# A mixer's first two input projections computed together, and its gate products moved to the end of each step

## The chip, the cores and the metric

The kernel runs on the 8 cores of one Trainium2 chip. Each core computes 64 of the 512 tokens of the output and reads all weights by itself; nothing is exchanged between cores. The metric is the device time in microseconds of the slowest core. TensorE is called PE, VectorE DVE, ScalarE ACT, GpSimd POOL, and SP is the engine that issues most loads.

## What is computed

A decoder layer in float32, with one sequence of 512 tokens of width 2048:

```python
proj = x @ w_in + b_in
xr, gr, ca, cg, g_rnn, g_conf = split(proj)          # 2048 columns each
xr = causal_dwconv(xr, width 4)
h = rg_lru(xr)       # gates r, i = sigmoid(block products of xr, 16 blocks of 128); then a scan over the tokens
y_rnn = (h * gelu(gr)) @ w_rnn_out
c = causal_dwconv(ca * sigmoid(cg), width 31)
y_conf = silu(layer_norm(c)) @ w_conf_out + b_conf_out
mix = (sigmoid(g_rnn) * y_rnn + sigmoid(g_conf) * y_conf) @ w_mix_out
x = layer_norm(a * x + mix)
x = layer_norm(a * x + cross_attention(x, mem))       # q, k, v, o of 2048 x 2048
x = layer_norm(a * x + peer(x))                       # 128 experts of 16384 per token, rows of u and v gathered
```

## The kernel before

**Stages.** The mixer comes first, in 16 steps (`for c in range(KC)`, L499 on PE), then the output product of the mixer, cross-attention, and the expert stage. Only the mixer's 16 steps are touched.

**A step.** The recurrence needs all tokens before a core's own, so each core computes `xr` for 512 tokens. Step c does block c of 128 of the 2048 features. Its projection `xr(c)` is 16 products of 128 x 128 by 128 x 512, each as three products of a split into a high and a low part (L460 to L462), 48 in all, in two halves of 24. `w_hi` is made by ACT (`w_his`, L775), `w_lo` by DVE (`w_los`, L1006), both of the projection of the next step, one step ahead; the two halves have one buffer each, so the next weights' high part waits for the half of the projection that reads the buffer (`xr_half`). x is split in the same way at the start, in four pieces (`x_hi`, `x_lo`). The result goes to PSUM bank 0 (`xr_bank`). DVE reads it with mask and bias into `lru_padded` (`lru_first`, L1036), ACT and DVE do the width-4 convolution, its result is split too, and PE multiplies it with the block's two gate matrices (`lru_gates`, L465, six products). ACT and DVE then compute the recurrence (`lru_second`) with one scan over the tokens.

**The other work of a step.** Beside this each step consumes a list of weight tiles of 1 MB from `SLOTS` (L109 to L120): `cg0`, `ca0`, `cg1`, `ca1` (tiles of the conformer's window, `window_tile`, L421), then `gr`, `grnn`, `gconf`, `rnn`, `cfo` (`square_tile`, L411). The sixteen steps have 3, 7, 8, 9, 8, 9, 9, 9, 9, 9, 6, 4, 5, 5, 5, 4 tiles; three `rnn` tiles follow. The gate products of a step stand in the middle of its list: behind half of its tiles (L516). DVE fills its time in steps 3 to 9 with the 62 taps of the width-31 convolution; all but three of a step's taps stand before `lru_second` in its order, and three within it.

**Loads.** SP issues all tiles in one order (`load_order`, L131) into a ring of seven buffers; before a load it waits until the tile seven places earlier is used up, and everything behind waits with it. A buffer that held `xr` weights is free when `w_lo` is made, one of x when its low part and a copy of its last columns are. The weights of `xr(c + 1)` stand third in the list of step c. After the last projection six more buffers open. ACT issues the bias rows of the window (`load_row`, twelve small transfers for a pair of rows, 0.77 MB) before step 0's work and again in step 3, in front of `w_his`. Three other orders matter: in step 3 and step 6 DVE computes the window's gate (`window_gate`, L1011) ahead of `lru_first`; in step 10 it sums the conformer's statistics ahead of `lru_first(11)`; in step 11 it normalizes between `w_los` and `lru_second`, and PE's `cfo` tiles of step 12 wait for the result, `conf_out` (L1210).

## Time and profile before

| | |
|---|---|
| Median of 3 runs (1166.56 to 1188.69) | 1167.9 us |
| The profiled execution's own time | 1165.4 us |
| Its span (core 7, the slowest; the others from 1156.1) | 1163.6 us |
| PE busy in the span | 946.5 us, 81% |
| DVE busy | 518.0 us, 45% |
| ACT busy | 212.4 us, 18% |
| Moved by DMA, mean rate | 376.26 MB, 323 GB/s |
| The chain that ended last | DMA 40%, PE 37%, DVE 12% |

Times are from the span's start. The span is that of the slowest of the 8 cores. A PE instruction's duration contains its pipeline, so a run of products is measured best from start to start. In a timeline, the number in brackets is the idle time of the engine before the instruction and what ended it; several equal instructions in a row are merged and their count stands behind x.

### The profile page before, as it was taken

The numbers are of one execution on the slowest core, as the hardware profiler recorded it, in microseconds if no ns is written. First come the engines' busy times: TensorE is split into PE (matmuls) and PEld (weight loads), VectorE is DVE, ScalarE is ACT, GpSimd is POOL, SyncE is SP. The second block draws the span as 40 slices with busy tenths as digits, with TensorE's granted clock in tenths as the row PEclk, the third lists the DMA queues.
The fourth block names the chain that finished last, engine by engine and source line by source line (L and its number), as shares of the span: only waits on it lengthen the run. The fifth ranks groups of instructions, "written<-read, shape, count | busy, mean of one in ns | idle before, by whom it ended". The sixth has DMA issues, their size and how long they took to land.

```text
span 1163.6 us, 11506 instructions; the slowest of 8 cores (1156.1 to 1163.6 us)
## 1 busy us (share of the span) xinstructions
PE 946.5 (81%) x4712; PEld 448.6 (39%) x4712; DVE 518.0 (45%) x899; ACT 212.4 (18%) x285; POOL 129.3 (11%) x148
## 2 busy tenths in 40 slices
PE   4799999999889999898679996825999768666665
PEld 3455455555445556333126531712434322111111
DVE  4334478778774743401001000489999870000001
ACT  4334133433234553300001100110000000000000
POOL 1000000000000000000000010042334322322310
PEclk9999999999999999898999999766555658999999
DMA  9998799999999989999999999899999999999996
GB/s 261 314 320 276 240 327 330 335 331 333 339 323 348 311 291 311 321 349 345 335 347 340 335 342 339 271 324 345 344 320 347 344 326 343 345 331 340 346 327 239
DMA packets 54852, 376.26 MB, mean 323 GB/s; under 512 B 6392, under 2 KB 7032, under 8 KB 10000
## 3 DMA queue, kind: packets, MB, share of 16 engines
...
HBM read 373.94 MB, written 0.52 MB: 322 GB/s over the span
## 4 chain that ended last, share of the span: by engine, by line
DMA 40%; PE 37%; DVE 12%; issue 7%; ACT 3%; ACTq 1%; SPq 0%; POOL 0%; DVEq 0%; POOLq 0%
DMA ring<-d_peer_v,expert_rows 16%; PE psum L417 8%; DMA ring<-d_peer_u,expert_rows 6%; PE psum L460 4%; PE psum L461 4%; PE psum L462 4%; PE psum L430 4%; DMA ring<-d_cg 3%; DMA ring<-d_k 3%; DMA ring<-d_xo 3%; DMA ring<-d_q 3%; DMA ring<-d_mix 2%; PE psum L646 2%; DVE work L1407 2%; DMA ring<-d_rnn 2%
## 5 line engine op out<-in xcount | busy, mean ns | idle before, releaser
L767 PE MATMUL psum<-ring,act_spread 128*64 128x512 f32 x512 | 124.7, 612 | 64.5 <-DMA ring<-d_peer_v,expert_rows 64.5
L750 PE MATMUL psum<-x_rows,pick_row 128*128 128x512 f32 x256 | 140.9, 681 | 22.6 <-DVE work L1407 22.2
L1407 DVE SCALAR_TENSOR_TENSOR work<-ring,psum 128x1024 f32<-128x1024 f32 x128 | 148.0, 1218 | 13.1 <-DMA ring<-d_peer_u,expert_rows 11.5
L460 PE MATMUL psum<-x_hi,w_hi 128*128 128x512 f32 x256 | 103.1, 403 | 16.0 <-DVE w_lo L1008 14.1
L417 PE MATMUL psum<-ring,work 128*64 128x512 f32 x384 | 92.8, 622 | 25.4 <-DMA ring<-d_xo 10.7
L1246 DVE SCALAR_TENSOR_TENSOR residual<-residual,psum 128x1024 f32<-128x1024 f32 x3 | 3.7, 1221 | 244.8 <-PE psum L767 194.3
L461 PE MATMUL psum<-x_lo,w_hi 128*128 128x512 f32 x256 | 101.1, 395 | 0.0
L462 PE MATMUL psum<-x_hi,w_lo 128*128 128x512 f32 x256 | 101.0, 395 | 0.0
L750 PEld LDWEIGHTS psum<-x_rows,pick_row 128*128 128x128 f32 x256 | 62.4, 301 | 100.0 <-DVE work L1407 98.4
L417 PE MATMUL psum<-ring,x_window 128*64 128x512 f32 x384 | 87.5, 598 | 10.1 <-DMA ring<-d_gconf 6.3
L767 PEld LDWEIGHTS psum<-ring,act_spread 128*64 128x64 f32 x512 | 32.2, 138 | 157.5 <-DMA ring<-d_peer_v,expert_rows 109.0
L405 POOL DMA_INDIRECT ring<-d_peer_u,expert_rows x64 | 60.6, 946 | 172.0 <-DVE work L1407 95.1
L386 POOL MEMSET act_spread<- 128x4096 f32 x1 | 3.5, 3512 | 658.7 <-DVE work L1109 658.7
L405 POOL DMA_INDIRECT ring<-d_peer_v,expert_rows x64 | 59.9, 936 | 137.9 <-PE psum L767 105.3
L430 PE MATMUL psum<-ring,x_window 128*32 128x512 f32 x512 | 67.9, 602 | 5.5 <-DMA ring<-d_cg 5.4
L460 PEld LDWEIGHTS psum<-x_hi,w_hi 128*128 128x128 f32 x256 | 49.0, 191 | 37.8 <-DVE w_lo L1008 14.1
L417 PEld LDWEIGHTS psum<-ring,work 128*64 128x64 f32 x384 | 27.3, 142 | 86.4 <-issue 41.8
L462 PEld LDWEIGHTS psum<-x_hi,w_lo 128*128 128x128 f32 x256 | 48.8, 191 | 10.6
L461 PEld LDWEIGHTS psum<-x_lo,w_hi 128*128 128x128 f32 x256 | 48.9, 191 | 9.7
L1036 DVE SCALAR_TENSOR_TENSOR lru_padded<-psum,vec,mask 128x512 f32<-128x512 f32 x16 | 12.0, 750 | 90.0 <-PE psum L462 88.3
L912 ACT ACTIVATE work<-residual,stat 128x1024 f32<-128x1024 f32 x3 | 3.5, 1151 | 256.6 <-DVE stat L1230 256.6
L417 PEld LDWEIGHTS psum<-ring,x_window 128*64 128x64 f32 x384 | 26.2, 136 | 62.5 <-issue 45.9
...
## 6 DMA issues: line engine op xcount, KB each, us to landing
...
```

Source lines behind the costliest of these rows:

```text
L405: pool.indirect_dma_start(ring[g % SLOTS_ALL][:, :], None, dram["peer_u" if g < OWN else "peer_v"], bass.IndirectOffsetOnAxis(ap=rows[:, t ...
L417: ins = pe.matmul(psum[k * OWN:(k + 1) * OWN, 2 * p + b, :], lhs_k, tile(t)[:, k * w + b * BANK:k * w + (b + 1) * BANK], start=first, stop ...
L430: pe.matmul(win_own[t[0][:2]][to:to + HALO, :], own, tile(t)[:, r * HALF + b * BANK:r * HALF + (b + 1) * BANK], start=k == 0, stop=k == KC ...
L460: pe.matmul(xr_bank, wh, xh, start=kk == 0, stop=False)
L461: pe.matmul(xr_bank, wh, xl, start=False, stop=False)
L462: ins = pe.matmul(xr_bank, wl, xh, start=False, stop=kk == KC - 1)
L646: ins = pe.matmul(psum[k * OWN:(k + 1) * OWN, g, :], pm_t[:, g * D + c * P + k * OWN:g * D + c * P + (k + 1) * OWN], tile(t)[:, q * HALF + ...
L750: ins = pe.matmul(psum[:, 2 + 2 * (i % 3) + b, :], pick[:, t * QUAD:(t + PARTS) * QUAD], x_rows[:, k * HALF + b * BANK:k * HALF + (b + 1) ...
L767: ins = pe.matmul(psum[k * OWN:(k + 1) * OWN, b, :], spread[:, n * OWN:(n + 1) * OWN], ring[g % SLOTS_ALL][:, k * HALF + b * BANK:k * HALF ...
L1036: dve.scalar_tensor_tensor(xp[:, RNN_K - 1:], xr_bank, col("b_xr", c), mask[:, :], ALU.add, ALU.mult).then_inc(V.sem, V.mark(f"xp{c}"))
L1246: dve.scalar_tensor_tensor(xres[:, :], xres[:, :], ALPHA, pair(p), ALU.mult, ALU.add, accum_out=stat[:, 0:1]).then_inc(V.sem, V.mark(f"{na ...
L1407: dve.scalar_tensor_tensor(junk[k][:, :], ring[t % SLOTS_ALL][:, k * HALF:(k + 1) * HALF], 1.0, pair(1 + i % 3), ALU.mult, ALU.mult, accum ...
```

## The change

- `xr(0)` and `xr(1)` are computed together while x arrives: per piece of x, a quarter of each. The weights of `xr(1)` get split buffers of their own, which lie over the work and residual tiles that are used later; the result goes to PSUM bank 6. The load order begins with xr(0), x piece 0, xr(1), x pieces 1, 2, 3. Step 1 has no projection of its own.
- The gate products of steps 0 to 14 are issued behind the last tile of the step, directly ahead of the next projection. In step 15 they stay behind its second tile. The two small statistics products of steps 10 and 11 move behind the fourth and the second tile.
- The bias rows of the first window are loaded at the start of step 1, behind the end of `xr(1)`, and the small load `consts` is issued behind the third window tile.

```diff
--- before.py
+++ after.py
@@ -130,11 +130,11 @@
 
 def load_order():
 
-    order = [("xw", 0), ("xr", 0), ("xw", 1), ("xw", 2), ("xw", 3)]
+    order = [("xr", 0), ("xw", 0), ("xr", 1), ("xw", 1), ("xw", 2), ("xw", 3)]
     for c, tiles in enumerate(SLOTS):
         for i, t in enumerate(tiles):
             order.append(t)
-            if i == 1 and c + 1 < KC:
+            if i == 1 and 1 < c + 1 < KC and c:
                 order.append(("xr", c + 1))
     return order + REST, LATER
 
@@ -169,6 +169,8 @@
         stat = sb("stat", [P, 8])
         soft = sb("softmax", [P, 8])
         ring = [sb(f"ring{i}", [P, D]) for i in range(RING)]
+        with ExitStack() as early:
+            w1_hi, w1_lo = (sb(f"w_first_{n}", [P, D], F32R, early) for n in ("hi", "lo"))
         tm = [sb(f"work{i}", [P, HALF]) for i in range(3)]
         xres = sb("residual", [P, HALF])
         cwin = sb("conf_window", [P, KC * WIN])
@@ -243,7 +245,13 @@
         win_halo = {"cg": psum[:, 1, 0:M], "ca": psum[:, 1, M:2 * M]}
 
 
-        xr_bank = psum[:, 0, :]
+        xr_bank = [psum[:, 6 if c == 1 else 0, :] for c in range(KC)]
+
+        def halves_of(c, s):
+
+            if c == 1:
+                return w1_hi[:, s * HALF:(s + 1) * HALF], w1_lo[:, s * HALF:(s + 1) * HALF]
+            return w_hi[s][:, :], w_lo[s][:, :]
 
 
         KEY_BANKS = (0, 1, 6, 0)
@@ -343,7 +351,7 @@
                         sp.dma_start(vec[:, :], dram["vecs"]).then_inc(vec_in, 16)
                         sp.dma_start(mask[:, :], dram["mask"].to_broadcast([P, SEQ])).then_inc(mask_in, 16)
                         sp.dma_start(gw[:, :], dram["gates_w"][0]).then_inc(gw_in, 16)
-                    if t == ("xr", 1):
+                    if t == ("cg0", 2):
                         sp.dma_start(consts[:, :], dram["consts"]).then_inc(const_in, 16)
                     if t == ("rnn", KC - 1):
 
@@ -446,21 +454,24 @@
                                            src[:, j * P:(j + 1) * P], square[IDENT])
                     ins.then_inc(E.sem, E.mark(f"T_{name}"))
 
-                def xr(c, s):
-
-                    if c:
+                def xr(c, part):
+
+                    half, k0 = part // 2, part % 2 * HK // 2
+                    if c < 2:
+                        pe.wait_ge(x_lo_made, part + 1)
+                    elif part == 0:
                         pe.wait_ge(V.sem, V.at(f"xp{c - 1}"))
-                    pe.wait_ge(w_lo_made, 2 * c + s + 1)
-                    for k in range(HK):
-                        kk = s * HK + k
-                        if c == 0 and k % 4 == 0:
-                            pe.wait_ge(x_lo_made, kk // 4 + 1)
-                        wh, wl = w_hi[s][:, k * P:(k + 1) * P], w_lo[s][:, k * P:(k + 1) * P]
+                    pe.wait_ge(w_lo_made, 2 * c + half + 1)
+                    hi, lo = halves_of(c, half)
+                    for k in range(k0, k0 + HK // 2):
+                        kk = half * HK + k
+                        wh, wl = hi[:, k * P:(k + 1) * P], lo[:, k * P:(k + 1) * P]
                         xh, xl = x_hi[:, kk * SEQ:(kk + 1) * SEQ], x_lo[:, kk * SEQ:(kk + 1) * SEQ]
-                        pe.matmul(xr_bank, wh, xh, start=kk == 0, stop=False)
-                        pe.matmul(xr_bank, wh, xl, start=False, stop=False)
-                        ins = pe.matmul(xr_bank, wl, xh, start=False, stop=kk == KC - 1)
-                    ins.then_inc(xr_half, 1)
+                        pe.matmul(xr_bank[c], wh, xh, start=kk == 0, stop=False)
+                        pe.matmul(xr_bank[c], wh, xl, start=False, stop=False)
+                        ins = pe.matmul(xr_bank[c], wl, xh, start=False, stop=kk == KC - 1)
+                    if part % 2:
+                        ins.then_inc(xr_half, 1)
 
                 def lru_gates(c):
                     pe.wait_ge(V.sem, V.at(f"gw_lo{c}"))
@@ -497,12 +508,14 @@
 
 
                 for c in range(KC):
-                    xr(c, 0)
-                    xr(c, 1)
                     if c == 0:
+                        for part in range(4):
+                            xr(0, part)
+                            xr(1, part)
                         pe.wait_ge(x96_made, 4)
-                    if c == 11:
-                        conf_stat(1)
+                    elif c > 1:
+                        for part in range(4):
+                            xr(c, part)
                     for i, t in enumerate(SLOTS[c]):
                         if c == 3 and i == 2:
                             pe.wait_ge(const_in, 16)
@@ -513,10 +526,12 @@
                             pe.wait_ge(A.sem, A.at("gr_tm"))
                             pe.wait_ge(V.sem, V.at("gr_tm"))
                             transposes("gr", xres, 3)
-                        if i == (len(SLOTS[c]) + 1) // 2:
+                        if c == KC - 1 and i == 2:
                             lru_gates(c)
-                            if c == 10:
-                                conf_stat(0)
+                        if c == 10 and i == 4:
+                            conf_stat(0)
+                        if c == 11 and i == 2:
+                            conf_stat(1)
                         n, k = t
                         if n in ("cg0", "ca0", "cg1", "ca1"):
                             if t == ("cg1", 0):
@@ -535,6 +550,8 @@
                             if n == "gconf":
                                 pe.wait_ge(V.sem, V.at("gr_bias"))
                             square_tile(3, xown(k), t, k == 0, k == KC - 1)
+                    if c + 1 < KC:
+                        lru_gates(c)
                 for t in REST:
                     lru_out(t[1])
                 pe.wait_ge(V.sem, V.at("merged"))
@@ -774,10 +791,10 @@
             def _(act):
                 def w_his(c, s):
                     in_ring(act, ("xr", c))
-                    if c:
+                    if c > 1:
 
                         act.wait_ge(xr_half, 2 * c + s - 1)
-                    act.activation(w_hi[s][:, :], tile(("xr", c))[:, s * HALF:(s + 1) * HALF], ACT.Copy)\
+                    act.activation(halves_of(c, s)[0], tile(("xr", c))[:, s * HALF:(s + 1) * HALF], ACT.Copy)\
                        .then_inc(w_hi_made, 1)
 
                 def window_tanh(k):
@@ -842,11 +859,11 @@
                        .then_inc(A.sem, A.mark(name))
 
                 for q in range(4):
+                    if q < 2:
+                        w_his(q, 0)
+                        w_his(q, 1)
                     in_ring(act, ("xw", q))
                     act.activation(x_hi[:, q * D:(q + 1) * D], tile(("xw", q))[:, :], ACT.Copy).then_inc(x_hi_made, 1)
-                    if q == 0:
-                        for s in range(2):
-                            w_his(0, s)
 
                 act.wait_ge(V.sem, V.at("sp_abs"))
                 act.activation(sp[0], sp[1], ACT.Exp, scale=-1.0).then_inc(A.sem, A.mark("sp_exp"))
@@ -854,7 +871,8 @@
                 act.activation(sp[3], sp[2], ACT.Ln).then_inc(A.sem, A.mark("sp_ln"))
                 act.wait_ge(vec_in, 16)
                 for c in range(KC):
-                    if c == 0:
+                    if c == 1:
+                        act.wait_ge(xr_half, 4)
                         load_row(act, "b_cg0", xres)
                         load_row(act, "b_ca0", gfm)
                     if c in (3, 6):
@@ -877,7 +895,7 @@
                         act.wait_ge(V.sem, V.at("ca0"))
                         load_row(act, "b_cg1", xres)
                         load_row(act, "b_ca1", gfm)
-                    if c + 1 < KC:
+                    if 0 < c < KC - 1:
                         w_his(c + 1, 0)
                         w_his(c + 1, 1)
                     if c == 7:
@@ -1005,8 +1023,8 @@
 
                 def w_los(c, s):
                     dve.wait_ge(w_hi_made, 2 * c + s + 1)
-                    dve.tensor_tensor(w_lo[s][:, :], tile(("xr", c))[:, s * HALF:(s + 1) * HALF],
-                                      w_hi[s][:, :].bitcast(F32), ALU.subtract).then_inc(w_lo_made, 1)
+                    hi, lo = halves_of(c, s)
+                    dve.tensor_tensor(lo, tile(("xr", c))[:, s * HALF:(s + 1) * HALF], hi.bitcast(F32), ALU.subtract).then_inc(w_lo_made, 1)
 
                 def window_gate(k):
 
@@ -1028,12 +1046,12 @@
 
                 def lru_first(c):
 
-                    dve.wait_ge(xr_half, 2 * c + 2)
+                    dve.wait_ge(xr_half, 3 if c == 0 else 2 * c + 2)
                     if c:
                         dve.wait_ge(V.sem, V.at(f"conv{c - 1}_3"))
                     else:
                         dve.wait_ge(G.sem, G.at("pad"))
-                    dve.scalar_tensor_tensor(xp[:, RNN_K - 1:], xr_bank, col("b_xr", c), mask[:, :],
+                    dve.scalar_tensor_tensor(xp[:, RNN_K - 1:], xr_bank[c], col("b_xr", c), mask[:, :],
                                              ALU.add, ALU.mult).then_inc(V.sem, V.mark(f"xp{c}"))
 
                 def lru_conv(c):
@@ -1112,12 +1130,12 @@
                     ins.then_inc(V.sem, V.mark(name))
 
                 for q in range(4):
+                    if q < 2:
+                        w_los(q, 0)
+                        w_los(q, 1)
                     dve.wait_ge(x_hi_made, q + 1)
                     dve.tensor_tensor(x_lo[:, q * D:(q + 1) * D], tile(("xw", q))[:, :],
                                       x_hi[:, q * D:(q + 1) * D].bitcast(F32), ALU.subtract).then_inc(x_lo_made, 1)
-                    if q == 0:
-                        for s in range(2):
-                            w_los(0, s)
 
                 dve.wait_ge(vec_in, 16)
                 lam = vec[:, COLS["lam"]:COLS["lam"] + KC]
@@ -1167,7 +1185,7 @@
                            .then_inc(V.sem, V.mark("conf_sum1"))
                     lru_first(c)
                     lru_conv(c)
-                    if c + 1 < KC:
+                    if 0 < c < KC - 1:
                         w_los(c + 1, 0)
                         w_los(c + 1, 1)
                     if c == 11:
```

## Rows read from the trace of the kernel before

**Rows 1.** page, section 4: shares of the chain that ended last, by engine
```profile
DMA 40%; PE 37%; DVE 12%; issue 7%; ACT 3%; ACTq 1%; SPq 0%; POOL 0%; DVEq 0%; POOLq 0%
```

**Rows 2.** stretches, core 7: length, busy PE PEld DVE ACT POOL, PEclk, DMA share, GB/s
```profile
46.00:48.00 2.00, 2.00 (x19) 0.49 (x12) 1.64 (x2) 0.29 (x1) 0.00 (x0) 0.50 0.93 334
62.00:90.00 28.00, 28.00 (x256) 15.80 (x247) 9.28 (x13) 8.95 (x11) 0.00 (x0) 1.00 0.98 317
90.00:96.00 6.00, 6.00 (x72) 2.53 (x74) 3.34 (x6) 1.79 (x4) 0.00 (x0) 1.00 0.29 105
400.00:460.00 60.00, 59.16 (x259) 33.62 (x256) 31.37 (x42) 30.36 (x39) 0.00 (x0) 1.00 0.87 284
480.00:600.00 120.00, 94.50 (x404) 33.09 (x398) 15.70 (x20) 6.55 (x10) 0.00 (x0) 0.93 0.99 342
```

**Rows 3.** timeline of PE, core 7, start: start, us, engine, line, work, count [idle before]
```profile
44.24 1.06 PE L430 MATMUL psum<-ring,x_window 128*32 128x512 f32 x8 [4.01 <-DMA ring<-d_cg]
...
48.58 0.53 PE L460 MATMUL psum<-x_hi,w_hi 128*128 128x512 f32 x1
```

**Rows 4.** timelines of ACT and DVE, core 7, the conversions of the last pieces of x
```profile
21.59 1.91 ACT L846 ACTIVATE x_hi<-ring 128x2048 fp32r<-128x2048 f32 x1 [0.52 <-DMA ring<-d_xw]
...
21.10 4.80 DVE L1116 TENSOR_TENSOR x_lo<-ring,x_hi 128x2048 fp32r<-128x2048 f32 x2 [2.50 <-ACT x_hi L846]
```

**Rows 5.** timeline of PE, core 7, where steps 1, 2 and 4 begin
```profile
59.71 1.06 PE L430 MATMUL psum<-ring,x_window 128*32 128x512 f32 x8
...
79.62 0.50 PE L460 MATMUL psum<-x_hi,w_hi 128*128 128x512 f32 x1
...
146.00 1.07 PE L430 MATMUL psum<-ring,x_window 128*32 128x512 f32 x8 [1.43 <-DMA ring<-d_cg]
...
148.72 0.50 PE L460 MATMUL psum<-x_hi,w_hi 128*128 128x512 f32 x1
```

**Rows 6.** timelines of DVE, ACT's queue and SP's queue, core 7, step 3
```profile
122.86 0.75 DVE L1036 SCALAR_TENSOR_TENSOR lru_padded<-psum,vec,mask 128x512 f32<-128x512 f32 x1 [9.55 <-PE psum L462]
...
136.72 2.36 DVE L1008 TENSOR_TENSOR w_lo<-ring,w_hi 128x1024 fp32r<-128x1024 f32 x2 [8.42 <-ACT w_hi L780]
...
131.49 4.03 ACTq L312 DMA_DIRECT2D work<-d_rows  x6
...
139.11 1.28 SPq L338 DMA_DIRECT2D ring<-d_cg  x3
```

**Rows 7.** timeline of PE, core 7, steps 10 to 12
```profile
364.76 1.94 PE L417 MATMUL psum<-ring,h_own 128*64 128x512 f32 x8 [1.45 <-DMA ring<-d_rnn]
...
383.40 0.47 PE L472 MATMUL psum<-lru_conv_hi,lru_gates_hi 128*128 128x512 f32 x1 [1.82 <-DVE lru_conv_lo L1053]
...
384.96 3.65 PE L417 MATMUL psum<-ring,h_own 128*64 128x512 f32 x16
...
405.33 0.47 PE L472 MATMUL psum<-lru_conv_hi,lru_gates_hi 128*128 128x512 f32 x1 [0.29 <-DVE lru_conv_lo L1053]
```

**Rows 8.** timeline of DVE, core 7, steps 9 to 11
```profile
332.66 0.69 DVE L1080 SCALAR_TENSOR_TENSOR lru_la<-lru_la,mask 128x512 f32<-128x512 f32 x1
...
340.81 0.23 DVE L1101 SCALAR_TENSOR_TENSOR h_own<-lru_la,work 128x64 f32<-128x64 f32 x1
...
361.99 0.69 DVE L1080 SCALAR_TENSOR_TENSOR lru_la<-lru_la,mask 128x512 f32<-128x512 f32 x1 [1.54 <-ACT lru_la L825]
...
371.38 1.99 DVE L1166 TENSOR_REDUCE conf_stats<-conv 128x64 f32<-128x1024 f32 x1 [1.13 <-ACT conv L906]
377.87 0.75 DVE L1036 SCALAR_TENSOR_TENSOR lru_padded<-psum,vec,mask 128x512 f32<-128x512 f32 x1 [4.51 <-PE psum L462]
...
398.66 1.22 DVE L1210 SCALAR_TENSOR_TENSOR conv<-conv 128x1024 f32<-128x1024 f32 x1
```

**Rows 9.** timelines of DVE, its first read of xr(15): core 0, then core 7
```profile
457.15 0.75 DVE L1036 SCALAR_TENSOR_TENSOR lru_padded<-psum,vec,mask 128x512 f32<-128x512 f32 x1 [6.38 <-PE psum L462]
...
465.53 0.75 DVE L1036 SCALAR_TENSOR_TENSOR lru_padded<-psum,vec,mask 128x512 f32<-128x512 f32 x1 [6.42 <-PE psum L462]
```

## The prediction

> **What bounds the kernel now.** I read the page first. The chain that ended last is 40% DMA and 37% TensorE [rows 1]: neither alone sets the time, and each stage has to be read by itself. The stretches say which is which [rows 2]. From 480 us on, DMA is 0.99 busy at 342 GB/s while PE waits for tiles. Before that, in the mixer (its 16 steps end near 466 us), both are nearly full, and they take turns: DMA is 0.29 busy at 90 to 96 us and 0.87 at 400 to 460 us, where PE has no idle time worth naming. There the ring of seven tiles is full and DMA can start nothing until PE gives a slot back. So the question is how much earlier the last projection of the mixer, xr(15), ends. What then follows is a serial DMA-bound rest. How much of a shift at that point reaches the end can be read between two cores of the same execution: VectorE takes xr(15) at 457.15 us on core 0 and at 465.53 us on core 7 [rows 9]; their spans are 1156.1 and 1163.6 us. 8.4 us there are 7.5 us at the end: a factor of 0.9.
>
> The timeline of the start [rows 3] shows the hole that the change aims at. After the first projection and two window tiles, the third window tile arrives only at 44.24, after 4.01 us of idle PE. Then xr(1) starts at 48.58 and the tiles of step 1 at 59.71 [rows 5]: 11.1 us of pure PE time in which a full queue of tiles lands.
>
> **The start, new.** The six first transfers are xr(0), piece 0, xr(1), pieces 1 to 3. The fourth piece is now the sixth tile instead of the fifth; it was converted from 21.59 us on [rows 4], so now from 21.6 + 3.1 = 24.7 (a tile of 1.05 MB at 342 GB/s [rows 2]). ScalarE takes 1.9 for it, VectorE 2.4 more [rows 4]: 29.0. Two projections are 2 x 11.1 = 22.2 us of PE [rows 3, 5], a quarter of each per piece, 5.5 us. The last pair of quarters could start at 29.0, but the third piece comes a tile earlier, near 26, and its pair of 11.1 us, with what is left of the second pair in front of it, keeps PE until about 29 + 5.5; so both end near 40 to 45, and I take 40 because the window tiles that follow wait for DMA anyway. Two window tiles, which are there, and the third, which is too by then, are 7 tiles' share of rows 5: step 1 (seven tiles and a gate product) is 79.62 - 59.71 = 19.9 us, a gate product is 384.96 - 383.40 = 1.56 us [rows 7], so a tile is 2.6. Step 0 ends at 40 + 7.8 + 1.6 = 49.4, instead of 59.7 as the point where step 1's tiles may begin. For PE alone xr(2) would begin at 49.4 + 19.9 = 69.3.
>
> But those tiles must have landed. DMA ran dry at 90 + 0.29 x 6 = 91.7 us [rows 2], when all 24 tiles that the ring allowed were there. The seventeenth, the last of step 1, is seven tiles and one 0.26 MB load of gate weights earlier, at the 317 GB/s of that stretch: 91.7 - 7.6/0.317 = 67.7 us. The same bytes precede it in both kernels: the bias rows (0.77 MB, issued by ScalarE) only move from the x loads into step 1. So xr(2) begins at 67.7 + 2.6 + 1.6 = 71.9 instead of 79.62: **7.7 us**, not 11.1. ScalarE's twelve issues of those rows stand in front of xr(2)'s conversion. Six cost 4.03 us [rows 6], so 8.1. Behind step 0's gates at 49.4 stand the first recurrence on ScalarE (I put 5 us, an estimate under the 8.4 of one on VectorE with taps [rows 8]), those issues, and then what step 3 shows from the projection to the low part less its own issues, 16.2 - 8.1 = 8.1 [rows 6]: 70.6, just in front of 71.9. I take nothing for it; late by 5, with a recurrence twice as long, would be the other end.
>
> **Step 3.** In step 3 the slot of xr(4) comes free only when VectorE has made its low part: first read of the projection at 122.86, twelve ScalarE issues, w_lo from 136.72 for 2.36, and SP's next issue at 139.11 [rows 6], 16.2 us behind the projection. SP issues in order, so all later loads stand behind it. The tile lands 6.9 us after the issue, at 146.00, with PE waiting 1.43 us [rows 5]. The chain is untouched by the change and moves with the projection, 7.7 us, and DMA with it. PE though has had no gate product in the middle of the step; it comes to the tile earlier, waits longer, and pays tile and gates behind it: 2.6 + 1.6 instead of 2.7. Cost 1.5 us; PE's lead is 6.2, DMA's 7.7.
>
> **Steps 4 to 10.** From 160 to 365 us DMA and PE are both full; DMA's lead lies between 6.2 (PE, which gives the slots back) and 7.7. I take 7. VectorE's taps run before each recurrence and fill the time up to a later gate product, so the recurrence, 332.66 to 340.81 + 0.23 with three taps, 8.4 us [rows 8], fits beside the next projection's 11.1. Its start waits for a ScalarE pass over 512 columns behind the gates: I put 0.8 us, between 0.5, a quarter of the 1.91 that one over 2048 takes [rows 4], and that whole. The last DMA-bound tile is the one at 364.76 [rows 7]; it comes at 357.8. Behind it now stand its own 1.85 and the gates' 1.56: xr(11) begins at 361.2 instead of 366.6. Lead 5.4.
>
> **Steps 11 to 15.** Before, PE waited 1.82 us for the gates' input in step 11 and 0.29 in steps 12, 13 and 14 (one row stands for three) [rows 7]. At a step's end, four or five tiles of 1.8 us cover the 5.5 us that the input takes; these waits go. What is late next is VectorE: the recurrence of step 10 ran from 361.99 to the end of the statistics' sum at 371.38 + 1.99, 11.4 us [rows 8]. It now starts 0.8 behind the gates, at 362.0, and ends at 373.4, 1.1 behind xr(11)'s end. From there to the conformer's output is one VectorE and ScalarE chain, 377.87 to 398.66 + 1.22, 22.0 us [rows 8], and the four cfo tiles wait for it: 395.4, then 4 x 1.82 and gates, so xr(13) begins at 404.3. Before: 405.33 + 1.56 + 3.65 = 410.5 [rows 7]. Lead 6.2; with 0.29 twice, 6.8 at xr(15)'s end. Step 15 keeps its order.
>
> **Sum.** 6.8 x 0.9 = 6.1 us. The profiled execution took 1165.4 us (span 1163.6 and 1.8 around it) and would take 1159.3. The median shown is 1167.9, 2.5 above it, so the forecast stands at 1167.9 - 6 = **1162 us**. The `consts` load, one transfer of 0.33 MB, moves on SP's queue by two issues and is not read until step 3: nothing. SBUF for the second weight pair lies over work and residual tiles that nobody needs yet, PSUM bank 6 is unused then; both at nothing, covered by the wait of the row loads for xr(1).
>
> **Rivals.** (1) *The whole projection is won.* If tile 17 lands early enough, 11.1 is kept, and the waits of 1.82 + 3 x 0.29 go too: 13.8 x 0.9 = 12.4, 1155.5 us. For: DMA has holes (0.29, 0.87). Against: the landing time above, and the chain in step 3. (2) *It is given back.* A gate product behind a tile that PE waits for costs 1.5 us, as in steps 3 and 10; if DMA cannot run ahead in steps 7, 8 and 9 either, three more: (6.8 - 4.5) x 0.9 = 2.1, 1166 us. (3) *Slower, by the clock in step 1.* The tile at 44.24, after 4.01 us of idle, took until 48.58, 4.3 us instead of 2.6 [rows 3], with a granted clock of 0.50 at 46 to 48 us [rows 2], its lower level of 1.2 GHz. Now all seven tiles of step 1 may come one by one. If each ran so, step 1's tiles end at 49.4 + 30.4, xr(2) begins at 81.4, 1.8 late, and with the 0.9 that the rest gives back (7.7 to 6.8) the end is 2.4 later: 1170 us. Break-even is at 4.0 us per tile ((79.6 - 0.9 - 51.0) / 7). Against it: waits of 1.43 and 1.45 us [rows 5, 7] left the next tile at full speed (2.7 and 1.9 us), and the gaps here would be some 0.6 us.
> The Trainium skill, TensorE: Matmul & The Clock Gate, "HAM oscillation — how this bites in real kernels", describes that: where the work per tile is shorter than the wait for the next, the clock is throttled anew at every tile. By that rule the time would be that of rival 3; by the rows on the short waits it stays at the forecast.
>
> **How the numbers follow.** Forecast 0.60 (its own range 1158 to 1165), rival 1 0.13, rival 2 0.17, rival 3 0.07, others 0.03. Range 1155 to 1169: it holds rivals 1 and 2 and the most part of the other end for the late conversion. A measurement of this kernel tells about 2%, 23 us, from no change, and no case reaches that; 0.03 each way is left for what I have not seen.
>
> **What would show it.** xr(2) starting near 72 with PE waiting for cg and ca tiles before it, at clock 1.00 (69: rival 1; 81: rival 3); no dry DMA near 92 us; SP still held by w_lo in step 3 and a PE wait of about 3.5 us behind it; VectorE's first read of xr(11) coming one us after PE ends it; no wait for gate inputs but in step 15; VectorE's read of xr(15) near 458.7 on the slowest core. I am wrong if DMA lands tile 17 at another time, if w_lo of step 2 or 7 stops SP, or if the rest does not follow the shift.

## The result and the profile after

The changed kernel took **1183.9 us** in the median (1182.0 to 1225.1, four runs), against 1178.3 for the kernel before (1166.6 to 1193.7, the three runs shown and one more). The ratio is 1.0137, interval 1.0113 to 1.0162; it is taken over the executions in which neither die (cores 0 to 3, cores 4 to 7) as a whole was longer at a lower granted clock, so an execution with one such pair of cores on each die can still be in it. So it went slower by 1.4%, and 1183.9 is far outside my range of 1155 to 1169. The profiled execution took 1182.04 us.

The first view shows such pairs: the span and mean granted clock of each core, changed kernel:

```profile
core 0: 1146.7 us, clock 0.901
core 1: 1155.2 us, clock 0.902
core 2: 1180.2 us, clock 0.881
core 3: 1172.2 us, clock 0.860
core 4: 1179.6 us, clock 0.870
core 5: 1170.6 us, clock 0.874
core 6: 1150.4 us, clock 0.895
core 7: 1158.9 us, clock 0.893
```

Four cores, 0, 1, 6 and 7, are *shorter*, each by 4.7 to 9.4 us, than the same core of the kernel before (1156.1, 1162.9, 1156.3 and 1163.6); four, 2 to 5, are 12 to 34 us longer than those four. The metric is the slowest core, so the four long ones are the result. In each of the five executions recorded for the changed kernel two pairs of neighbouring cores were long and two were not: 2-3 and 4-5 in four of them, 0-1 and 2-3 in the fifth.

The page of core 2, its granted clock in forty slices of 29.5 us, and the chain's shares, which answer to [rows 1]:

```profile
PEclk9998888889999999987888899867898557899998
...
PE 40%; DMA 39%; DVE 10%; issue 8%; ACT 3%; ACTq 1%; SPq 0%; POOL 0%; DVEq 0%; POOLq 0%
```

PE and DMA have merely changed places in the chain; nothing there tells of 17 us. The clock row does: six slices of 8 in the mixer. The stretches tell its height (columns: stretch and length, busy PE, PEld, DVE, ACT, POOL, PEclk, DMA share, GB/s), first core 2 of the profile before, then core 2 and core 7 of the changed kernel:

```profile
100.00:240.00 140.00, 140.00 (x981) 73.99 (x974) 101.16 (x146) 48.12 (x64) 0.00 (x0) 1.00 0.94 316
```

```profile
100.00:240.00 140.00, 138.47 (x864) 74.46 (x856) 83.37 (x120) 39.30 (x51) 0.00 (x0) 0.81 0.81 272
...
400.00:460.00 60.00, 58.73 (x260) 36.71 (x258) 34.88 (x46) 30.22 (x39) 0.00 (x0) 1.00 0.87 303
...
556.00:671.00 115.00, 105.08 (x504) 45.58 (x502) 10.34 (x19) 11.17 (x19) 0.00 (x0) 0.81 1.00 338
```

```profile
62.00:90.00 28.00, 27.86 (x246) 15.84 (x238) 14.84 (x20) 14.01 (x17) 0.00 (x0) 1.00 0.95 287
90.00:96.00 6.00, 6.00 (x78) 2.28 (x68) 0.00 (x0) 0.00 (x0) 0.00 (x0) 1.00 0.98 341
...
100.00:240.00 140.00, 133.15 (x916) 72.07 (x916) 95.22 (x137) 44.76 (x60) 0.00 (x0) 0.98 0.94 307
```

Core 2 had a granted clock of **0.81** in these 140 us. The whole stretch runs from 93 to 253 us on cores 2 and 3 and from 89 to 250 us on cores 4 and 5. PE is 0.99 busy in it, hardly a wait opens, and DMA's share is 0.81 where core 7 has 0.94: PE had become the bound, at a clock that is neither of the two levels. One projection takes 12.8 us there instead of 11.0. The kernel before had PE just as busy on this core in the same 140 us, at 1.00. At 400 to 460 us core 2 is back at 1.00. Cores 2 and 3 were at 0.81 once more from 512 to 671 us, with a break near 550, where DMA is the bound (its share is 1.00 in the last line), and that cost them next to nothing: their mean span is 1176.2 us, that of cores 4 and 5, which had only the stretch in the mixer, 1175.1. Core 7 also shows what I had forecast: the dry DMA at 90 to 96 us [rows 2] is filled, 0.29 to 0.98.

VectorE's read of xr(15) gives the sum of the mixer, where [rows 9] had 457.15 on core 0 and 465.53 on core 7. Core 2 of the kernel before, then cores 0, 2 and 7 of the changed kernel:

```profile
456.29 0.75 DVE L1036 SCALAR_TENSOR_TENSOR lru_padded<-psum,vec,mask 128x512 f32<-128x512 f32 x1 [6.42 <-PE psum L462]
```

```profile
449.77 0.75 DVE L1054 SCALAR_TENSOR_TENSOR lru_padded<-psum,vec,mask 128x512 f32<-128x512 f32 x1 [3.32 <-PE psum L472]
...
481.00 0.75 DVE L1054 SCALAR_TENSOR_TENSOR lru_padded<-psum,vec,mask 128x512 f32<-128x512 f32 x1 [3.32 <-PE psum L472]
...
459.66 0.75 DVE L1054 SCALAR_TENSOR_TENSOR lru_padded<-psum,vec,mask 128x512 f32<-128x512 f32 x1 [3.31 <-PE psum L472]
```

On the cores that kept their clock it comes 7.4 and 5.9 us earlier (forecast 6.8 earlier, 458.7 on core 7). On core 2 it comes 24.7 us late.

Two things are therefore to be explained: the part of the work on an undisturbed core, where the change gained about what I said, and the stretch at 0.81, for which I had no term.

### The profile page after: what moved, and what is told of

The parts are those of the page before. It is cut to its first block, busy times and chain, and to the rows that moved or that the text cites. A ratio compares the mean times of both kernels' runs of the same rounds, so it can differ in the third digit from the quotient of the medians.

```text
span 1180.2 us, 11495 instructions; the slowest of 8 cores (1146.7 to 1180.2 us)
## 1 busy us (share of the span) xinstructions
PE 962.4 (82%) x4712; PEld 455.3 (39%) x4712; DVE 517.6 (44%) x899; ACT 212.5 (18%) x285; POOL 128.9 (11%) x148
## 4 chain that ended last, share of the span: by engine, by line
PE 40%; DMA 39%; DVE 10%; issue 8%; ACT 3%; ACTq 1%; SPq 0%; POOL 0%; DVEq 0%; POOLq 0%
DMA ring<-d_peer_v,expert_rows 16%; PE psum L425 10%; DMA ring<-d_peer_u,expert_rows 6%; PE psum L470 4%; PE psum L472 4%; PE psum L471 4%; PE psum L438 4%; DMA ring<-d_k 3%; DMA ring<-d_mix 3%; DMA ring<-d_q 2%; PE psum L663 2%; DMA ring<-d_xo 2%; DMA ring<-d_gconf 2%; PE psum L442 2%; DVE work L1425 2%
## 5 line engine op out<-in xcount | busy, mean ns | idle before, releaser
L767 PE MATMUL psum<-x_rows,pick_row 128*128 128x512 f32 x256 | 117.1, 559 | 51.1 <-DVE work L1425 50.9
L425 PE MATMUL psum<-ring,work 128*64 128x512 f32 x384 | 99.6, 672 | 11.2 <-DMA ring<-d_xo 4.7
L470 PE MATMUL psum<-x_hi,w_hi 128*128 128x512 f32 x240 | 97.1, 404 | 14.3 <-DVE x_lo L1137 14.3
L425 PE MATMUL psum<-ring,x_window 128*64 128x512 f32 x384 | 95.0, 644 | 10.7 <-DMA ring<-d_gconf 7.0
L471 PE MATMUL psum<-x_lo,w_hi 128*128 128x512 f32 x240 | 96.7, 403 | 0.0
L472 PE MATMUL psum<-x_hi,w_lo 128*128 128x512 f32 x240 | 96.7, 403 | 0.0
L767 PEld LDWEIGHTS psum<-x_rows,pick_row 128*128 128x128 f32 x256 | 49.6, 241 | 117.5 <-DVE work L1425 117.0
L438 PE MATMUL psum<-ring,x_window 128*32 128x512 f32 x512 | 75.8, 667 | 5.7 <-DMA ring<-d_cg 3.1
L425 PEld LDWEIGHTS psum<-ring,work 128*64 128x64 f32 x384 | 30.9, 151 | 74.4 <-issue 51.1
L1098 DVE SCALAR_TENSOR_TENSOR lru_la<-lru_la,mask 128x512 f32<-128x512 f32 x16 | 11.1, 693 | 90.8 <-ACT lru_la L842 90.8
```

The source lines that it names most:

```text
L425: ins = pe.matmul(psum[k * OWN:(k + 1) * OWN, 2 * p + b, :], lhs_k, tile(t)[:, k * w + b * BANK:k * w + (b + 1) * BANK], start=first, stop ...
L438: pe.matmul(win_own[t[0][:2]][to:to + HALO, :], own, tile(t)[:, r * HALF + b * BANK:r * HALF + (b + 1) * BANK], start=k == 0, stop=k == KC ...
L470: pe.matmul(xr_bank[c], wh, xh, start=kk == 0, stop=False)
L471: pe.matmul(xr_bank[c], wh, xl, start=False, stop=False)
L472: ins = pe.matmul(xr_bank[c], wl, xh, start=False, stop=kk == KC - 1)
L767: ins = pe.matmul(psum[:, 2 + 2 * (i % 3) + b, :], pick[:, t * QUAD:(t + PARTS) * QUAD], x_rows[:, k * HALF + b * BANK:k * HALF + (b + 1) ...
```

## The experiments

**What each theory is.** Theory A: the change itself brings the 0.81 stretches, because PE works more densely from 15 us on. Theory B: the chip hands them out, whatever the kernel. (The expectations of the first three sets of runs use other letters: there A is the unbroken run of gates and projection, B the joint start, and C the chip.) A third question ran beside them: where in the mixer the gain is made and lost.

To count, I take the four pairs of neighbouring cores (0-1, 2-3, 4-5, 6-7) of each execution, since both cores of a pair were at 0.81 together wherever a trace shows it. A pair counts as *held* when its mean span is 12 us or more above the level of the undisturbed pairs of that kernel, which is their mean without the few pairs that lie 7 to 12 us above it; these few count as neither. In the kept traces one such stretch, when it lay in the mixer as a whole, made its pair 19 to 27 us longer, but one that ran over the mixer's end only 13 (`rows_later`, cores 0 and 1), and one behind the mixer does not show in the span. So the count is one of stretches in the mixer, and its bound is sharp only for whole ones: in `rows_later` two pairs lie within half a us under it. Pairs of one execution are not independent either.

### First set of runs: the halves, the data, a repetition

All kernels of a set ran on one chip, which can be another one in another set. (Some expectations say "call" for a set.) `joint_only` has the joint start and leaves the gate products in the middle of the step (the two statistics products go back too, not shown):

```diff
-                        if c == KC - 1 and i == 2:
+                        if i == (len(SLOTS[c]) + 1) // 2:
                             lru_gates(c)
...
-                    if c + 1 < KC:
-                        lru_gates(c)
```

> The joint start alone, with the gate products back in the middle of each step. The changed kernel was throttled: cores 2 to 5 had a granted clock of 0.81 from about 90 to 252 us and ended 15 to 25 us behind cores 0, 1, 6, 7, which gained 5 to 9 us. Theory A (the longer unbroken run of split products, gates directly ahead of a projection, sets off the limit): no stretch at 0.81 here, all cores near 1150 to 1160, about 1160 us. Theory B (the joint start, with PE busy from 15 us on and no pause, sets it off): the same four cores at 0.81 from about 90 us, about 1182 us. Theory C (it has nothing to do with the change but with the chip or the hour): as many throttled cores in the runs of the kernel before.

`gates_only` is the kernel before with only the gate products moved (and the two statistics products with them, not shown):

```diff
-                        if i == (len(SLOTS[c]) + 1) // 2:
+                        if c == KC - 1 and i == 2:
                             lru_gates(c)
...
+                    if c + 1 < KC:
+                        lru_gates(c)
```

> The gate products at the end of each step alone, with the start of the kernel before. Theory A (the unbroken run of gates and projection sets off the limit): 0.81 on some cores for some 160 us, about 1180 us or more. Theory B (the joint start does): no stretch at 0.81; time within 3 us of the kernel before, since the 1.5 us that gates cost behind a late tile and the 2 to 3 us of gate waits that go nearly cancel. Theory C: like the kernel before, whatever that does.

`low_zero` is the changed kernel with low parts of the weights and of x that are zero:

```diff
-                    dve.tensor_tensor(lo, tile(("xr", c))[:, s * HALF:(s + 1) * HALF], hi.bitcast(F32), ALU.subtract).then_inc(w_lo_made, 1)
+                    dve.tensor_tensor(lo, hi.bitcast(F32), hi.bitcast(F32), ALU.subtract).then_inc(w_lo_made, 1)
...
-                    dve.tensor_tensor(x_lo[:, q * D:(q + 1) * D], tile(("xw", q))[:, :],
+                    dve.tensor_tensor(x_lo[:, q * D:(q + 1) * D], x_hi[:, q * D:(q + 1) * D].bitcast(F32),
```

> The changed kernel with the low parts of x and of the projection weights written as zeros (the high part less itself), so two of three products of each projection have a zero operand; same instructions, same waits, other data. It leaves the low parts out of the projection. If the 0.81 is a limit on what TensorE draws (theories A and B): no stretch at 0.81 in the mixer, all cores at 1.00 from 50 to 350 us, and the slowest core near 1159, so about 1160 us. If it is a matter of timing or of the chip (theory C): four cores at 0.81 from 90 us as in the changed kernel, about 1182 us.

`after_again` is the changed kernel, unaltered.

> The changed kernel unaltered, on the same chip and in the same rounds as the three others. If the throttling belongs to the change (theories A and B): again 0.81 on four cores from about 90 us for about 160 us, the slowest core 1180, ratio to the kernel before 1.010 to 1.018. If it belongs to the chip or the hour (theory C): other cores, other stretches or none, and a ratio between 0.994 and 1.018 that doesn't repeat.

| first set | median us | held pairs | undisturbed pairs, us |
|---|---|---|---|
| kernel before (7 runs) | 1209.9 | 24 of 28 | 1161.1 |
| joint_only (6) | 1220.9 | 23 of 24 | (one pair, 1155.7) |
| gates_only (6) | 1205.2 | 18 of 24 | 1159.6 |
| low_zero (5) | 1215.3 | 18 of 20 | 1150.3 |
| after_again (4) | 1208.8 | 14 of 16 | 1151.8 |

On this chip, at that time, the kernel *before* was held as much as the changed one, and its median went from 1168 to 1210 us. For the kernel before that is known from the spans and mean clocks of its executions alone; `gates_only`, which has the old start, has such a stretch in its trace, on core 6 from 54 to 216 us:

```profile
60.00:200.00 140.00, 140.00 (x1034) 70.06 (x1034) 66.41 (x93) 36.99 (x48) 0.00 (x0) 0.81 0.80 259
```

So 0.81 is not something that only the change brings. Zero low parts, which give two of the three products of each projection a zero operand, did not help; stretches of core 7 of `low_zero` (columns as above):

```profile
60.00:90.00 30.00, 30.00 (x218) 17.36 (x214) 13.05 (x18) 10.93 (x16) 0.00 (x0) 0.81 0.99 320
100.00:240.00 140.00, 140.00 (x888) 75.26 (x878) 84.02 (x121) 39.31 (x51) 0.00 (x0) 0.82 0.82 269
300.00:360.00 60.00, 59.15 (x225) 30.07 (x225) 42.29 (x59) 18.48 (x23) 0.00 (x0) 0.81 0.98 311
```

Here core 7 was held from 45 to 206 us, from 212 to 374 and from 385 to 524. With nearly everything held, this set could not tell the halves apart: the lower share of `gates_only` is three pairs against the kernel before, in six executions.

### Second set of runs: a repetition on another chip, a pause, and the row loads

`after_third` is the changed kernel, `gates_only_2` is `gates_only`, each unaltered.

> The changed kernel again, for counting. So far the granted clock fell to 0.81 for stretches of some 160 us, always on two neighbouring cores together, and a pair's time lies on levels about 22 us apart: before 1160, 1183, 1205; changed 1153, 1177, 1201. Theory B (the joint start makes such stretches more frequent): mean clock of all cores below that of the kernel before by 0.01 to 0.03, and the slowest core no faster than before, although its levels are 7 us lower. Theory C (the stretches come from the chip alone): equal mean clocks within 0.005, and then a time 5 to 8 us under the kernel before.

> The gate products at the step's end with the old start, again, for counting. Theory B: mean clock as in the kernel before within 0.01, time 0 to 5 us under it. Theory A (the unbroken run of gates and projection brings the stretches): mean clock below the kernel before like the changed kernel. Theory C: no difference in clocks between any two of these kernels.

`pause_at_2` makes PE wait ahead of xr(2) until the recurrence of step 1 is done, so that PE stands idle once between 70 and 82 us:

```diff
                     elif c > 1:
+                        if c == 2:
+                            pe.wait_ge(V.sem, V.at("own1"))
```

> The changed kernel with a pause of TensorE ahead of xr(2): it waits there for the end of the recurrence of step 1, some 7.5 us, so that from step 2 on it runs at the time of day of the kernel before. Theory B in the form that what was done since the start sets off the limit by 90 us: as few stretches as the kernel before, mean clock equal to it within 0.01, unthrottled cores at the kernel before's 1160. In the form that the start's own burst (22 us of split products without pause from 16 us on) sets it off: as many stretches as the changed kernel. Theory C: the same clocks as all others.

`rows_later` moves ScalarE's twelve row loads of step 3 behind `w_his`, so that they no longer hold up `w_lo` and with it SP:

```diff
+                    if 0 < c < KC - 1:
+                        w_his(c + 1, 0)
+                        w_his(c + 1, 1)
                     if c == 3:
...
-                    if 0 < c < KC - 1:
-                        w_his(c + 1, 0)
-                        w_his(c + 1, 1)
```

> The changed kernel with ScalarE's twelve bias row loads of step 3 behind the conversion of xr(4)'s weights instead of ahead of it. In the changed kernel SP stood until 131 us on core 7 for that conversion, PE then waited 5.6 us for the next tile and ran it at half clock. If that chain costs what I read from it, unthrottled cores gain 5 to 8 us on the changed kernel at the end (levels 1146, 1169, 1193) and PE waits under 1 us in step 3; if DMA or VectorE is the bound right behind it, under 2 us. What the limit does is left open: PE is denser here, so by theory B not fewer stretches.

| second set | median us | held pairs | undisturbed pairs, us |
|---|---|---|---|
| kernel before (11 runs) | 1194.6 | 20 of 44 | 1159.2 |
| after_third (6) | 1191.1 | 13 of 24 | 1151.3 |
| gates_only_2 (6) | 1188.2 | 8 of 24 | 1159.7 |
| pause_at_2 (6) | 1197.3 | 10 of 24 | 1161.3 |
| rows_later (6) | 1194.3 | 16 of 24 | 1155.0 |

The pause is there, in the waits of PE on core 7 of `pause_at_2` (waited in total, times, longest):

```profile
PE psum L470 <- DVE h_own L1118: 7.6, 1, 7.6
```

In the same execution cores 2 and 3 had been at 0.81 since 46 us and stayed in that stretch until 206 us, but for a lower clock at the pause itself, and were in the next from 220 to 381 us; cores 4 and 5, with the pause behind them, came into one at 168 us. So the pause neither ended nor prevented one, and it cost more than the whole change had won: undisturbed pairs at 1161.3 instead of 1151.3, where the kernel before has 1159.2. The shares of held pairs in this set, 0.33 to 0.67, spread as wide between variants as between kernels with and without the joint start. Neither `after_third` nor `gates_only_2` has a share that differs from that of the kernel before by more than such counts can bear. The median of `after_third` is 3.5 us below it, where 5 to 8 had been expected if the chip decides.

`rows_later` did what it was made for. In `after_third` xr(4) begins at 145.1 us in the mean of the eight cores, here at 142.1. SP's queue on core 7 issued the load of the next `xr` weights, behind the slot that `w_lo` frees, at 131.81 us in `after_third` and at 127.45 in `rows_later` (first line, then the others):

```profile
131.81 1.96 SPq L346 DMA_DIRECT2D ring<-d_xr  x1
```

```profile
118.73 7.09 SPq L346 DMA_DIRECT2D ring<-d_cg  x4
127.45 0.33 SPq L346 DMA_DIRECT2D ring<-d_xr  x1
130.03 8.07 SPq L346 DMA_DIRECT2D ring<-d_ca  x4
```

Held cores lie in both means, so I compare the two cores that neither trace shows held in the mixer. On core 6 xr(4) begins at 137.6 against 139.1 us, xr(9) at 298.0 against 297.7, and the lead of 1.5 us is gone. On core 7 it is 139.1 against 141.4 and 298.9 against 301.8, and the lead is kept: xr(15) ends 2.8 us earlier. Their spans differ by +2.6 and -1.7 us. The wait in step 3 went on both, as expected, but the 5 to 8 us that I had expected at the end did not come: the undisturbed level is 1155.0 against 1151.3. Two cores do not settle whether a part of the lead survives.

### Third set of runs: a quiet chip

`before_again` and `after_fourth` are the two kernels unaltered.

> The kernel before, unaltered, with its own profile, for counting pairs of cores at 0.81 and for where such stretches begin. So far 20 of 44 pairs on one chip and 24 of 28 on another had one, unthrottled pairs at 1160 us. Theory B (the joint start makes them more frequent): clearly fewer than the changed kernel in the same rounds, under 0.4 against over 0.55. Theory C (the chip decides): the same share as the changed kernel within 0.15.

> The changed kernel, unaltered, in the same rounds. So far 10 of 20, 13 of 24 and 14 of 16 pairs had a stretch at 0.81. Unthrottled pairs near 1152 us under every theory (8 us below the kernel before's). Theory B: a share of throttled pairs at least 0.15 above the kernel before's, and a slowest core no faster. Theory C: the same share, and a median 5 to 8 us below the kernel before's.

`x_zero` makes both parts of x zero for the projections:

```diff
-                    act.activation(x_hi[:, q * D:(q + 1) * D], tile(("xw", q))[:, :], ACT.Copy).then_inc(x_hi_made, 1)
+                    act.activation(x_hi[:, q * D:(q + 1) * D], tile(("xw", q))[:, :], ACT.Copy, scale=0.0).then_inc(x_hi_made, 1)
...
-                    dve.tensor_tensor(x_lo[:, q * D:(q + 1) * D], tile(("xw", q))[:, :],
+                    dve.tensor_tensor(x_lo[:, q * D:(q + 1) * D], x_hi[:, q * D:(q + 1) * D].bitcast(F32),
```

> The changed kernel with the high and the low part of x written as zeros, so that every product of the projections streams zeros; same instructions and waits; it leaves x out of the projection of the recurrence, and only there. If the 0.81 answers to what TensorE's multipliers draw: no pair at 0.81 before 460 us, all pairs near 1152, also on a chip where the changed kernel shows them. If it answers to how busy TensorE is, whatever it multiplies, or to the chip alone: as many pairs at 0.81 as the changed kernel.

`high_only` keeps one of the three products of each projection:

```diff
-                        pe.matmul(xr_bank[c], wh, xh, start=kk == 0, stop=False)
-                        pe.matmul(xr_bank[c], wh, xl, start=False, stop=False)
-                        ins = pe.matmul(xr_bank[c], wl, xh, start=False, stop=kk == KC - 1)
+                        ins = pe.matmul(xr_bank[c], wh, xh, start=kk == 0, stop=kk == KC - 1)
```

> The changed kernel with one product of high parts instead of three products in each projection; it leaves the low parts out. TensorE has a third of the projections' work, 3.7 us a step instead of 11. If load on TensorE sets off the 0.81: none before 460 us. For the time: PE's share of the mixer's path goes, DMA (132 tiles of 1.05 MB at 342 GB/s, 405 us and the small transfers) bounds it, so the last projection ends near 430 instead of 452 on an unthrottled core and the whole takes 1130 to 1140 us; if VectorE and ScalarE's chain bounds it first, 1145.

| third set | median us | ratio to the kernel before | held pairs | undisturbed pairs, us |
|---|---|---|---|---|
| kernel before (19 runs) | 1172.8 | | 3 of 76 | 1164.0 |
| before_again (13) | 1172.7 | 0.9998 (0.9982 to 1.0015) | 2 of 52 | 1164.1 |
| after_fourth (6) | 1166.1 | **0.9937** (0.9912 to 0.9961) | 4 of 24 | 1156.9 |
| x_zero (9) | 1165.6 | 0.9939 (0.9918 to 0.9959) | 2 of 36 | 1158.1 |
| high_only (6) | 1157.9 | 0.9876 (0.9855 to 0.9897) | 0 of 24 | 1150.2 |

This chip seldom held anything, and here the change makes the kernel 6.7 us faster in the medians, close to the 6 of the forecast. `x_zero` can say nothing on the data, as there was nothing to stop. `high_only` says something else. It takes two thirds of the projection's PE time away (11.1 us become 3.8), 7.3 us in each of 16, some 117 us in all, and gains 8.2 us over `after_fourth`; I had expected 21 to 36. Stretch 160 to 360 us, core 7, `high_only` and then `after_fourth`:

```profile
160.00:360.00 200.00, 152.16 (x715) 63.14 (x708) 148.31 (x206) 66.38 (x87) 0.00 (x0) 0.94 1.00 334
```

```profile
160.00:360.00 200.00, 188.35 (x1018) 99.16 (x1010) 152.52 (x211) 68.58 (x89) 0.00 (x0) 0.99 0.98 327
```

PE is 0.76 busy instead of 0.94, and DMA's rate goes from 327 to 334 GB/s: the stretch was DMA's already, and PE time saved in it is worth little.

### Fourth set of runs: the halves on a quiet chip

This ran on the chip of the first set, about an hour later.

> The joint start alone, the gates where the kernel before has them. Theory A (the joint start's denser TensorE work from 15 to 70 us is what brings stretches at granted clock 0.81 more often): pairs of neighbouring cores are held in such a stretch about as often as in the whole change and clearly more often than in the kernel before of the same call. Theory B (the chip decides, not the edit): all four kernels of this call show the same share of held pairs within a tenth. For the level of cores that are not held: the lead at the start of the projection of step 2 is 10 to 11 us, DMA bounds steps 7 to 10 and leaves 1 to 2 us of it, so the ratio to the kernel before on undisturbed cores is 0.997 to 1.000 if the two parts add, and 0.994 if the gates bring nothing by themselves.

> The gates at the end of the step alone, the first two projections one after the other as before. Theory A: held pairs as often as in the kernel before of the same call. Theory B: the same share in all four kernels. Undisturbed cores: earlier runs put them within 1.5 us of the kernel before although the last projection ended about 3 us earlier, so the ratio is 0.998 to 1.001; if the gates carry the gain of steps 11 to 15 by themselves it is 0.995 to 0.997.

> The whole change again. On cores that are not held at clock 0.81 it is 6 to 8 us below the kernel before (ratio 0.9935 to 0.995). Theory A: held pairs clearly more often than before and gates alone; theory B: as often.

| fourth set | median us | ratio to the kernel before | held pairs | undisturbed pairs, us |
|---|---|---|---|---|
| kernel before (22 runs) | 1173.2 | | 9 of 88 | 1164.4 |
| joint_only_2 (11) | 1169.0 | 0.9968 (0.9955 to 0.9980) | 4 of 44 | 1160.6 |
| gates_only_3 (12) | 1173.0 | 1.0004 (0.9988 to 1.0020) | 2 of 48 | 1164.5 |
| after_fifth (6) | 1166.7 | **0.9936** (0.9916 to 0.9956) | 1 of 24 | 1157.7 |

Two results. **Holds:** all four kernels have between 0.04 and 0.10 of their pairs held, within the tenth that theory B gave. The same chip and the same kernel before had 24 of 28 in the first set and 9 of 88 in this one, so a state of the chip, not the kernel, makes the large difference; what that state is, no run shows. **Halves:** they do not add. Joint start 0.3%, gates nothing, both 0.6%. The joint start alone had been expected to lead by 10 to 11 us at xr(2); it leads by 4.5.

Where each gains and loses can be read from the starts of the projections, in the mean of the eight cores of each undisturbed profile (`before_again`, `after_fourth` and `high_only` from the third set, the others from the fourth; us from the span's start):

| | before_again | after_fourth | joint_only_2 | gates_only_3 | after_fifth | high_only |
|---|---|---|---|---|---|---|
| xr(2) starts | 78.3 | 71.0 | 73.8 | 79.4 | 70.9 | 72.6 |
| xr(3) | 110.3 | 102.8 | 105.8 | 111.0 | 102.7 | 101.5 |
| xr(4) | 146.8 | 141.9 | 142.8 | 148.9 | 141.0 | 138.6 |
| xr(7) | 241.1 | 236.7 | 237.1 | 243.5 | 236.2 | 230.8 |
| xr(10) | 338.1 | 335.6 | 334.8 | 342.6 | 335.4 | 330.2 |
| xr(11) | 363.9 | 360.2 | 360.7 | 367.3 | 359.6 | 356.1 |
| xr(12) | 386.6 | 380.2 | 382.8 | 387.3 | 379.6 | 376.4 |
| xr(15) | 452.3 | 445.4 | 448.5 | 452.4 | 444.8 | 435.7 |
| xr(15) ends | 463.5 | 456.5 | 459.7 | 463.5 | 455.9 | 439.5 |
| mean span | 1164.2 | 1157.3 | 1160.3 | 1163.4 | 1158.1 | 1152.0 |

The gates alone lose from 1.1 us at xr(2) to 4.5 us at xr(10): behind a tile that PE had to wait for, the gate products now stand between it and the projection. Then they win 3.8 us back by xr(12) and 0.6 more by xr(15), because their inputs are there when PE comes. The net is nothing. The joint start alone gets only 4.5 us at xr(2) and keeps 3.8 to the end. Why it gets so little is in PE's timeline of step 1, core 7 of `joint_only_2`:

```profile
62.70 0.47 PE L483 MATMUL psum<-lru_conv_hi,lru_gates_hi 128*128 128x512 f32 x1 [3.24 <-DVE lru_conv_lo L1069]
...
65.16 1.73 PE L438 MATMUL psum<-ring,x_window 128*32 128x512 f32 x8
```

Step 1 has no projection any more, so the recurrence of step 0 and the convolution of step 1 come one behind the other on VectorE, and gates in the middle of step 1 wait 3.24 us for them, with the next products at a lower clock behind it. In `after_fifth` the gates stand at the end of the step and there is only a wait of 1.14 us for a tile, with full speed behind it; xr(2) begins 4.0 us earlier on that core (the gates' last rows stand between):

```profile
65.47 1.06 PE L438 MATMUL psum<-ring,x_window 128*32 128x512 f32 x8 [1.14 <-DMA ring<-d_ca]
...
69.68 0.39 PE L470 MATMUL psum<-x_hi,w_hi 128*128 128x512 f32 x1
```

The two halves need each other at that point, and nearly all of the interaction is made there: at xr(2) the whole change leads by 7.4 us where the parts add up to 3.4 (4.5 less 1.1), at the end of xr(15) by 7.6 or 7.0 where they add up to 3.7. Through the rest of the mixer the wait for the gates' inputs goes with the gates' place, whatever the start. PE's waits for `lru_conv_lo` from 0 to 480 us on core 7 (total, times, longest) in `joint_only_2`, `gates_only_3` and `after_fifth`; `before_again` has 5.8 us in 7:

```profile
PE psum L483 <- DVE lru_conv_lo L1069: 8.1, 7, 3.2
```

```profile
PE psum L472 <- DVE lru_conv_lo L1055: 2.0, 1, 2.0
```

```profile
PE psum L483 <- DVE lru_conv_lo L1071: 2.0, 1, 2.0
```

## Why the prediction was wrong, and where it was right

**The step that failed** is in "how the numbers follow": "no case reaches that", with 0.03 each way for a move of over 2% and a range that took the mixer's clock as 1.00 but for one rival. There was no term for a granted clock of 0.81 on whole pairs of cores, which lay over steps 2 to 6 of the recorded execution. Its size, in the recorded execution: undisturbed cores have a mean span of 1152.8 us, the four held cores 1175.7, 23 us more; less the change's gain of about 7 this is nearly the 17 us between the slowest cores (1180.2 and 1163.6). The profiled execution of the kernel before had 1.00 in the dense stretches that I read [rows 2], but for 0.93 at 480 to 600 us, and its two fastest runs lie beside it. The third run shown, 1188.69 us, I took for scatter. It would roughly fit a pair held once (in the second set executions of the kernel before with such pairs took 1192 to 1195 us), but the spans of its cores are not on record.

The Trainium skill, TensorE: Matmul & The Clock Gate, "Part 1: The HAM clock gate", describes a peak-current limiter that takes a whole die to 13/16 of the clock (0.81) when several of its cores run dense matmuls, and holds it while the load lasts. The height agrees with the 0.81 here. The rest does not: pairs of cores were at 0.81, not dies (2-3 and 4-5, one pair on each, with 0-1 and 6-7 at 0.98 to 1.00 under the same load), a stretch ended after some 160 us with the mixer's work going on, and in the fourth set 79 of 88 pairs of the kernel before were not held. The same page says that zeroed inputs run unthrottled. That was not tested: in `low_zero` (18 of 20 pairs held) one of three products still had both of its operands, and `x_zero` ran where hardly a pair was held.

**Does the change make holds more frequent?** Held pairs of the whole change against the kernel before, by set: 14 of 16 against 24 of 28, 13 of 24 against 20 of 44, 4 of 24 against 3 of 76, 1 of 24 against 9 of 88. The first, second and fourth show no difference that such counts can bear; the third leans to more, but its four pairs lie in two of six executions, and the three in two of nineteen. What is shown is that the share moves from 0.10 to 0.86 for one and the same kernel on one and the same chip. Theory A in the form that only the change brings such stretches is excluded; a smaller effect of the kernel stays open. The recorded 1.0137 stays open in so far as the change was held in two pairs in each of five executions, while the two fastest of the kernel before are too short for a pair that was held for a whole stretch in the mixer; its fourth run, made later than the three shown, took 1193.7 us, which would fit a chip that held more by then, but the spans of its cores are not on record, so that this is argued and not shown.

**On undisturbed cores,** step by step, with the means of `before_again` and `after_fourth`:

- *The start.* Forecast 7.7 us, limited by the landing of the last tile of step 1; measured 78.3 − 71.0 = 7.3. Right in size. On core 7 of the recorded profile it was 10.7 (79.62 to 68.96), with PE hardly waiting for a tile: the core spread is nearly half the term. My cover for ScalarE's and VectorE's chain (the weights' conversion "just in front") held.
- *Rival 3, half clock in step 1,* did not occur on core 7: PEclk 1.00 at 62 to 90 us, above. On core 2 the last tile of the step ran at 0.50 behind a wait of 1.99 us, for 3.4 us in all, and xr(2) began at 74.03 there: the mechanism is real, at one tile instead of seven.
- *Step 3.* Forecast cost 1.5; measured 7.5 − 4.9 = 2.6 in the mean, and 5.9 on core 7 of the recorded profile (10.2 to 4.35), of which the rows of SP, ACT's queue, VectorE and PE tell the course:

```profile
118.19 2.90 ACTq L320 DMA_DIRECT2D residual<-d_rows  x5
121.12 6.31 ACTq L320 DMA_DIRECT2D work<-d_rows  x6
...
128.62 2.36 DVE L1027 TENSOR_TENSOR w_lo<-ring,w_hi 128x1024 fp32r<-128x1024 f32 x2 [10.64 <-ACT w_hi L797]
...
131.01 1.27 SPq L346 DMA_DIRECT2D ring<-d_cg  x3
...
138.14 1.93 PE L438 MATMUL psum<-ring,x_window 128*32 128x512 f32 x8 [5.61 <-DMA ring<-d_cg]
139.85 1.08 PE L442 MATMUL psum<-ring,x_window 128*32 128x256 f32 x8
140.70 1.82 PE L438 MATMUL psum<-ring,x_window 128*32 128x512 f32 x8
```

  The chain is the one of [rows 6], as forecast, but it was not "untouched": the second six issues took 6.31 us instead of 4.03, for a reason that no row shows. PE's wait is 5.61 us where I put 3.5, and after it the tile runs at a granted clock of 0.50, its lower level of 1.2 GHz, and takes 4.7 us instead of the 2.6 of my sum. (Cores and executions differ in this: core 7 of `after_fifth` waited 0.99 us there, that of `after_fourth` 5.75.) I had used short waits of 1.4 us to exclude that, in rival 3, and then wrote a wait of 3.5 us into step 3 without asking what clock follows it. The Trainium skill, TensorE: Matmul & The Clock Gate, "HAM oscillation — how this bites in real kernels", cited for rival 3, describes a tile that is throttled because its work is shorter than the wait for it; by that rule, the trace of step 3 agrees (2.6 us of work, a wait of 5.61, then 0.50 at 138 to 140 us).
- *Steps 4 to 10.* "I take 7": wrong. The lead falls from 4.9 at xr(4) to 4.4 at xr(7) and 2.5 at xr(10), and is 3.7 at xr(11), where the forecast had 5.4. This is rival 2's mechanism, at less than half its size: 1.9 us lost in steps 7 to 9, where rival 2 put 4.5. `gates_only_3` shows it alone, 1.1 us lost at xr(2), 2.4 at xr(7) and 4.5 at xr(10). `high_only` shows why little that PE saves here is kept: DMA is at 0.98 to 1.00.
- *Steps 11 to 15.* Forecast +1.4 (5.4 to 6.8), measured +3.3 (3.7 to 7.0). The waits for the gates' inputs went as forecast, all but that of step 15. Of the 1.9 us more, 0.8 lies in the kernel before: its step 11 took 22.7 us in `before_again` and 21.9 in the profile from which I forecast. Another 0.8 is that I put 0.29 for each of steps 13 and 14, where a step gains 0.7 (21.9 to 21.2); 0.14 of each is the projection itself, 10.82 us from the start of its first to the start of its last product with the gates elsewhere and 10.68 with them directly ahead, and the rest is not settled. VectorE's late chain is there, as a step 12 of 22.7 us between steps of 20.0 and 21.2, and no worse than forecast: steps 11 and 12 take 42.7 us together, forecast 43.1.
- *The end.* 7.0 us earlier at xr(15) give 6.9 in the mean span: nearer to 1 than my 0.9. The factor has an end: `high_only` ends xr(15) 17.0 us earlier than `after_fourth`, and its mean span is 5.3 us shorter. That DMA's lead had not grown by as much would explain it; it is argued, not shown.

So the sum of 6 us against 6.7 measured comes near by luck: two errors of opposite sign, near 2 us each, one up to xr(11) (too little lost) and one behind it (too little won). The mechanism of the start was right, the middle went part of the way of rival 2, and the judgement on 2% was wrong because an execution of the kernel before at 1188.69 us was not asked for its cause.
